# A weight-streaming decoder layer: token load in one transfer, last weight slab in two pieces, small stores issued earlier, and a shorter final root correction

### What does this kernel compute?

```python
def rmsnorm(x, g):
    y = xf * lax.rsqrt(jnp.mean(xf * xf, axis=-1, keepdims=True) + EPS)
    return (y * g).astype(x.dtype)

h = rmsnorm(x, norm_attn_g); z = h @ w_in          # 2048 -> 3072 + 512 + 64 + 1024 + 4096
c_kv = rmsnorm(c_kv, kv_norm_g)                    # also an output: kv latent, and rotary keys
merged = sigmoid(gA) * (attention @ w_attn_out) + sigmoid(gB) * (pooling @ w_pool_out)
x = x + merged @ w_o
x = x + conv_ffn(rmsnorm(x, norm_ffn_g))           # 2048 -> 2 x 5632 -> 2048, w_down last
y = rmsnorm(x, norm_final_g)                       # the last step
```

### What does the change do?

1. The tokens come in one transfer that SyncE issues ahead of everything else; all four groups of the gain scaling wait for it. The small gain vector is issued by ScalarE's queue instead of SyncE's.
2. The last slab comes in two pieces of 512 KB, and TensorE waits for each half.
3. The stores of `out_kv`, `out_kr`, `out_pool` and `out_conv` no longer wait for the last slab's landing: SyncE issues them right behind it. `out_kv` is read from a new tile `kv_own` that GpSimd copies out of `c_t`, and lies in one run for each partition.
4. For the final root ScalarE delivers r = sqrt(v)/2 (scale 0.25/D and a bias of eps/4), and VectorE computes 1/(r + (v/4)/r): v/4 and 1/r first, then one multiply-add, then a reciprocal. That is one correction step in four instructions instead of five. The norm ahead of the up-projection uses the form of `inverse_root` with one operation less (`one_column`).

```diff
         c_t = sb("c_t", [P, RT, ALL])
+        kv_own = sb("kv_own", [P, RT, TOK])
         kr_t = sb("kr_t", [DR + TOK, ALL])
...
-        x_in = [sem(f"x_in{i}") for i in range(4)]
+        x_in = sem("x_in")
         gain_in, vec_in, cst_in, hist_in, rows_sem = (sem(n) for n in ("gain_in", "vec_in", "cst_in", "hist_in", "rows_in"))
...
         raw_full = [sem(f"raw_full{s}") for s in range(RING)]
-        last_full = [sem(f"last_full{i}") for i in range(KK)]
+        last_full = [sem(f"last_full{i}") for i in range(2)]
         slab_used = sem("slab_used")
...
             sem(n) for n in ("kvsq_done", "kv_var", "kv_root", "c_done", "ctok_tr", "ctok_done"))
-        kr_done, rot_done, one_hot_done = sem("kr_done"), sem("rot_done"), sem("one_hot_done")
+        kr_done, kv_own_done, one_hot_done = sem("kr_done"), sem("kv_own_done"), sem("one_hot_done")
         z_taken, z_added, tr_done, dve_taken, act_taken = (
...
         ysq_done, y_gain, y_sum, y_root, y_rstd = (sem(n) for n in ("ysq_done", "y_gain", "y_sum", "y_root", "y_rstd"))
-        y_ready_a, y_ready_v = sem("y_ready_a"), sem("y_ready_v")
+        y_ready_a, y_ready_v, quarter_done = sem("y_ready_a"), sem("y_ready_v"), sem("quarter_done")
         v_step, p_step = sem("dve_step"), sem("pool_step")
...
         def _(sp):
-            sp.dma_start(vec[:, 0:KD], vecs[:, 0:KD]).then_inc(gain_in, 16)
+            sp.dma_start(xT[:, :, :], x_all).then_inc(x_in, 16)
             for g in range(NSLAB):
-                for i in range(4):
-                    if g == X_AT[i]:
-                        sp.dma_start(xT[:, 4 * i:4 * i + 4, :], x_all[:, 4 * i:4 * i + 4, :]).then_inc(x_in[i], 16)
                 if g == X_AT[3]:
...
                 if g == LAST:
-                    for i in range(KK):
-                        at = slice(i * CHUNK, (i + 1) * CHUNK)
+                    for i in range(2):
+                        at = slice(i * SLAB // 2, (i + 1) * SLAB // 2)
                         sp.dma_start(raw[slot_of(g)][:, at], slabs[g, :, at]).then_inc(last_full[i], 16)
...
                     sp.dma_start(g_row[:, :], g_final).then_inc(x1_in, 16)
-            for i in range(KK):
-                sp.wait_ge(last_full[i], 16)
-            sp.wait_ge(c_done, RT)
-            sp.dma_start(kv_out, c_t[:, :, TOK_IN_ALL:]).then_inc(out_done, 16)
+            sp.wait_ge(kv_own_done, 1)
+            sp.dma_start(kv_out, kv_own[:, :, :]).then_inc(out_done, 16)
             sp.wait_ge(kr_done, 1)
...
+            pool.wait_ge(c_done, RT)
+            nc.gpsimd.tensor_copy(kv_own[:, :, :], c_t[:, :, TOK_IN_ALL:]).then_inc(kv_own_done, 1)
+
             for n in range(8):
...
+            act.dma_start(vec[:, 0:KD], vecs[:, 0:KD]).then_inc(gain_in, 16)
             act.wait_ge(ones_done, 1)
...
             act.wait_ge(y_sum, 1)
-            root(ss[0:ROWS, 13:14], ps[0:ROWS, 7, 0:1], D, ROWS).then_inc(y_root, 1)
+            act.wait_ge(quarter_done, 1)
+            nc.scalar.activation(ss[0:ROWS, 13:14], ps[0:ROWS, 7, 0:1], ACT.Sqrt, bias=ss[0:ROWS, 12:13], scale=0.25 / D
+                                 ).then_inc(y_root, 1)
             act.wait_ge(y_rstd, 1)
...
             def tokens(i):
-                dve.wait_ge(x_in[i], 16)
+                dve.wait_ge(x_in, 16)
                 for k in range(4 * i, 4 * i + 4):
...
                     dve.wait_ge(n2_root, 1)
-                    inverse_root(rs2[0:ROWS, :], ss[0:ROWS, 5:6], ss[0:ROWS, 7:8], ss[0:ROWS, 6:7], D, ps[0:ROWS, 7, 0:1]
-                                 ).then_inc(rs2_done, 1)
-
-            dve.wait_ge(y_sum, 1)
+                    inverse_root(rs2[0:ROWS, :], ss[0:ROWS, 5:6], ss[0:ROWS, 7:8], ss[0:ROWS, 6:7], D, ps[0:ROWS, 7, 0:1],
+                                 True).then_inc(rs2_done, 1)
+
+
+            nc.vector.tensor_scalar(ss[0:ROWS, 12:13], const("eps", 1, ROWS), 0.25, None, ALU.mult).then_inc(quarter_done, 1)
             dve.wait_ge(y_root, 1)
-            inverse_root(ss[0:ROWS, 15:16], ss[0:ROWS, 13:14], ss[0:ROWS, 7:8], ss[0:ROWS, 6:7], D, ps[0:ROWS, 7, 0:1], True
-                         ).then_inc(y_rstd, 1)
+            own.add(nc.vector.tensor_scalar(ss[0:ROWS, 7:8], ps[0:ROWS, 7, 0:1], 0.25 / D, 0.25 * EPS, ALU.mult, ALU.add))
+            own.add(nc.vector.reciprocal(ss[0:ROWS, 6:7], ss[0:ROWS, 13:14]))
+            own.wait()
+            own.add(nc.vector.scalar_tensor_tensor(ss[0:ROWS, 6:7], ss[0:ROWS, 6:7], ss[0:ROWS, 7:8], ss[0:ROWS, 13:14],
+                                                   ALU.mult, ALU.add))
+            own.wait()
+            nc.vector.reciprocal(ss[0:ROWS, 15:16], ss[0:ROWS, 6:7]).then_inc(y_rstd, 1)
             dve.wait_ge(y_rstd, 1)
...
                     if g == LAST:
-                        pe.wait_ge(last_full[kk], 16)
+                        pe.wait_ge(last_full[2 * kk // KK], 16)
                     if name in BY_K:
...
                                   w[:, kk * CHUNK:(kk + 1) * CHUNK], q == 0 and kk < 2,
```

### Where does the old version spend its time?

How to read it: one execution, slowest core, us unless ns; L and a number is a source line. 1 busy time by engine, 2 the same in 40 slices (tenths; PEclk the granted TensorE clock), 3 DMA queues, 4 the chain that set the end, 5 groups by cost and what they waited for, 6 DMA issues and landing times.

```text
span 807.7 us, 8390 instructions; the slowest of 8 cores (805.5 to 807.7 us)
## 1 busy us (share of the span) xinstructions
PE 619.2 (77%) x3395; PEld 278.0 (34%) x3395; DVE 67.1 (8%) x180; ACT 85.9 (11%) x178; POOL 66.0 (8%) x177
## 2 busy tenths in 40 slices
PE   4898988899999986766676876776767767656664
PEld 3464333334443352243322222222222224334332
DVE  2514100010110000000000000000000000000000
ACT  2001112022222110000110000000000000000000
POOL 4000100030000000000011101111101110000000
PEclk9999999999999999999999999999999999999999
DMA  8999999999999999999999999999999999999996
GB/s 260 337 321 340 342 338 338 347 330 338 338 335 342 318 343 347 338 344 336 334 344 340 345 334 334 343 344 339 338 342 338 341 341 339 339 333 337 343 341 171
DMA packets 40212, 268.42 MB, mean 332 GB/s; under 512 B 5859, under 2 KB 6957, under 8 KB 8301
## 3 DMA queue, kind: packets, MB, share of 16 engines
q1 hardware_dynamic: 39098, 265.30, 97.5%
q0 software_dynamic: 736, 2.36, 0.9%
q10 hardware_dynamic: 340, 0.22, 0.1%
HBM read 267.20 MB, written 0.65 MB: 332 GB/s over the span
## 4 chain that ended last, share of the span: by engine, by line
DMA 97%; PE 1%; SPq 1%; issue 1%; DVE 0%; ACT 0%; DVEq 0%
DMA raw<-in_slabs 97%; PE ps L920 1%; SPq L347 0%; SPq L360 0%; SPq L353 0%; SPq L349 0%; ACT z_cos L678 0%; SPq L343 0%; DVEq L168 0%; DVE x L911 0%; ACT token_sums L497 0%; DVE token_sums L708 0%; DVE token_sums L695 0%; DVE token_sums L714 0%; DVE token_sums L704 0%
## 5 line engine op out<-in xcount | busy, mean ns | idle before, releaser
L920 PE MATMUL ps<-raw,h 128*42 128x512 f32 x704 | 170.2, 602 | 78.3 <-DMA raw<-in_slabs 74.8
L920 PE MATMUL ps<-raw,h_own 128*42 128x512 f32 (+1 forms) x512 | 119.2, 598 | 7.7 <-DMA raw<-in_slabs 7.7
L920 PE MATMUL ps<-raw,hid 128*42 128x256 f32 x704 | 85.9, 387 | 46.9 <-DMA raw<-in_slabs 46.9
L920 PEld LDWEIGHTS ps<-raw,h 128*42 128x42 f32 x704 | 43.8, 118 | 186.0 <-issue 159.5
L920 PEld LDWEIGHTS ps<-raw,hid 128*42 128x42 f32 x704 | 49.9, 119 | 81.8 <-issue 64.0
L494 ACT ACTIVATE z_sb<-ps,rstd_rows 106x512 f32<-106x512 f32 (+1 forms) x38 | 26.1, 687 | 318.1 <-PE ps L920 318.1
L920 PEld LDWEIGHTS ps<-both_groups,z_sb 106*128 106x128 f32 (+1 forms) x352 | 42.7, 191 | 30.5 <-issue 30.4
L920 PEld LDWEIGHTS ps<-raw,h_own 128*42 128x42 f32 (+1 forms) x512 | 29.4, 119 | 68.7 <-issue 65.1
L920 PE MATMUL ps<-both_groups,z_sb 106*128 106x42 f32 (+1 forms) x352 | 47.5, 285 | 0.0
L920 PE MATMUL ps<-h,raw 128*128 128x264 f32 (+1 forms) x160 | 37.0, 418 | 10.4 <-DMA raw<-in_slabs 10.4
L920 PE MATMUL ps<-raw,merged 128*42 128x256 f32 x256 | 30.9, 381 | 16.5 <-DMA raw<-in_slabs 16.5
(11 more groups left out here) (195 smaller groups left out, 324.2 us busy)
## 6 DMA issues: line engine op xcount, KB each, us to landing
raw<-in_slabs SPq DMA_DIRECT2D x248, 1024.0 KB, 12.3
xT<-in_x_all SPq DMA_DIRECT2D x4, 528.0 KB, 12.3
raw<-in_slabs SPq DMA_DIRECT2D x4, 256.0 KB, 9.8
raw<-in_slabs SPq DMA_DIRECT2D x1, 512.0 KB, 11.4
cst<-in_consts SPq DMA_DIRECT2D x1, 418.0 KB, 16.4
x<-in_x_tok SPq DMA_DIRECT2D x2, 168.0 KB
out_y<-x ACTq DMA_DIRECT2D x2, 84.0 KB
out_y<-x SPq DMA_DIRECT2D x2, 84.0 KB
```

The lines of the kernel that those rows point to most:

```text
L920: return nc.tensor.matmul(out, lhs, rhs, start=start, stop=stop, skip_group_check=True)
```

### What were the times without the change?

| what | before |
|---|---|
| time, median of 3 (lowest to highest) | 810.4 us (809.25 to 810.93) |
| the profiled execution's own time | 809.45 us |
| its span on the slowest core | 807.7 us (cores: 805.5 to 807.7) |
| PE / PEld busy | 619.2 us (77%) / 278.0 us (34%) |
| DVE / ACT / POOL busy | 67.1 / 85.9 / 66.0 us |
| bytes moved, mean rate | 268.42 MB, 332 GB/s |
| share of the SyncE queue's packets in 16 engines' span | 97.5% |
| chain that ended last, by engine | DMA 97%, PE 1%, SPq 1%, issue 1% |

### Did it help?

New time over old: 1.0042, so close to no change.

The changed kernel takes 813.51 us (median of 8 executions, 812.4 to 815.25) against 810.39 us before: ratio 1.0042, 95% interval 1.0029 to 1.0054. It is 0.4% slower, outside the predicted range. Executions in which a die was disturbed are left out of the ratios.

The account below looks back on a forecast made before the run. The prediction took the slab stream to bound the kernel. Gains of 0.8 us at the start, 0.2 us from the root and 0.1 us from the stores summed to 1.1 us, giving 809.3 us, range 807.6 to 811.1 us.

Parts of the forecast that it names:

- the first matmuls start later, but the ring covers that: Kernel start: all tokens stand before slab 0, delaying the first matmuls; the ring covers this, with no loss in the sum.
- the kernel is bound by its slab stream: Whole kernel: transfers are 97% of the chain that ended last; only queue filling and work behind the last landing matter.
- The gain at the start: Queue from 2 to 6 us: one long-row transfer first wins 0.8 us, about half of up to 1.6 us.
- The end: Behind the last slab's landing: 0.2 us from the root and at most 0.1 us from the small stores.
- the halves: Last slab in two pieces: TensorE would reach 800.60 us, ahead of its end at 800.75 us, so no cost.
- the root: Final root at the end: it loses one VectorE operation, worth 0.2 us.
- the early stores: Small stores between 799.68 and 803.72 us, in the final norm's shadow: moving them ahead gives 0.1 us at most.
- The strongest way to end slower: Stores hold back the last slab's second half, 0.9 us; later keys' matmuls fill the ring, 2 us: 812.2 us.
- slower by over 0.2%: Whole kernel's time: the outcome slower than before by more than the 0.2% bound, given chance 0.11.

Follow-up runs that it names:

- only the head changed: Kernel before with only the tokens in one transfer first and the gain vector through ScalarE's queue; 814.39 us, ratio 1.0047.
- the head put back: Changed kernel with tokens again in four pieces between the first slabs and the gain vector through SyncE, end still changed; 809.79 us, ratio 0.9995.

### Why was the prediction wrong?

**Main cause of the measured outcome.** The tokens, 2.1 MB, now stand ahead of slab 0, and TensorE's first matmul moved from 10.70 to 14.85 us (means of 8 cores, against the same kernel with only the tokens put back in four pieces between the first slabs, which took 809.79 us). TensorE's granted clock falls to 0.81 at 23 to 26 us in the changed kernel (at 16 to 22 us with the tokens put back) and, but for some 6 us near 0.5 in the stretch from 38 to 52 us, stays there until about 185 us; the mean clocks of nearly all executions, of before as of after, show this state (near 0.955). At that clock TensorE and not the weight stream is the chain from its first matmul to 276 us at the earliest and 339 us at the latest, by core. So 4.15 us at the start became 3.7 us at the end (813.51 us). A wait that held the first matmul back to 19.32 us, 8.62 us later, with the transfers of the kernel before, cost 8.2 us (818.03 us). With the tokens loaded as zeros the clock stays at 1.00 in that burst, and the late start costs 0.5 us, which is inside the noise (808.36 against 807.88 us).

**The step that failed: the first matmuls start later, but the ring covers that.** The ring of 12 slabs covers a late TensorE only for the transfers, for as long as there are free slots, and only if TensorE can catch up afterwards. It could not: on core 4 of the changed kernel it was busy without a break from 90 to 330 us, where at the full clock before it had stood idle for 9.5 us between 100 and 180 us alone. SyncE waited 77.7 us for it, and from 90 to 100 us the queue carried 224 instead of 338 GB/s. At the full clock it does catch up: with zero tokens and the late start SyncE waited only 0.6 to 10.1 us for it.

**The premise that the kernel is bound by its slab stream, because transfers are 97% of the chain.** True for the slowest core of the profile that was read; on the other seven it was 75% to 92%, and core 7 had TensorE in the chain from its first matmul to 104 us. And that profile was an exception: it had a clock of 0.98 to 0.99 on all eight cores, while in the 33 other executions of before whose clocks are on record no core stood above 0.960, but for one pair of cores in three of them. With the tokens put back in four pieces, at that clock, the matmuls on slabs alone were 34% of the chain of core 0 and the slab transfers 61%. Even the page of before held a warning: PE at 8 or 9 tenths in slices 2 to 14. At 0.81, 8 tenths of matmuls would fill the slice (0.8 / 0.81, an estimate that takes all of their time to go with the clock). The Trainium skill, page "TensorE: Matmul & The Clock Gate", section "Seeing it yourself", states a peak-current limiter that takes the whole die to 13/16 of TensorE's clock, 1.95 GHz, once three of its cores run dense matmuls, and that zeroed inputs run unthrottled. By that rule the traces agree in the level and in the zeros: 0.81 from 28 to 34 us with the real tokens, 1.00 in the same stretch with zero tokens. They differ in the whole die and in the certainty: pairs of cores kept 0.984 to 0.993 beside cores of their die at 0.947 to 0.958, and in the profile of before all eight stood at 1.00 through that stretch.

**The gain at the start: 0.8 us predicted from one transfer with long rows, about 0.1 us measured.** On core 4, from 2 to 4 us the rate rose from 208 to 299 GB/s, but it fell from 203 to 195 and from 299 to 271 GB/s in the next two windows. Over the first 20 us it was 261 against 259 GB/s: 0.04 MB more, 0.1 us. So the one transfer in front moved the slow spots of the start about and did not remove them; what causes them stays open.

**The end: 0.3 us predicted, right for the halves and the root.** The last slab in two halves cost nothing: on core 4 the last 32 matmuls again ran 3.67 us without a gap. The shorter root took 0.25 us off the way from the last matmul to the issue of `y` (2.97 to 2.72 us), as predicted with 0.2 us. For the early stores at most 0.1 us was predicted; SyncE's wait for the landing of `y` fell from 2.6 to 2.3 us (means of 8 cores), but with the old end and only the head changed it was 2.4 us, so a gain from the early stores is not shown. Timed together, with the tokens put back, these parts gave 809.79 against 810.32 us, ratio 0.9995 (0.9985 to 1.0004): too small to be told from nothing.

**The strongest way to end slower** named the ring running full after the later start of the keys' matmuls, with 2 us, next to 0.9 us for a second half of the last slab held back by the stores. The first was what happened, with 3.7 us; the second did not. The mechanism was thus seen and held for unlikely: 0.11 stood on slower by over 0.2%. What was missing was the clock that makes it the usual case.

### What carries over to other kernels?

A ring gives slack to the transfers, not to the engine that reads it. Before work is moved ahead of an engine's first instruction, sum that engine's work over the stretch in which it is busy at 8 or 9 tenths, at the clock that it is usually granted, not at that of one profile. If it comes out near the stream's own time, a later start counts nearly in full (here 3.7 us of 4.15 us, and 8.2 us of 8.62 us). Look at the clocks of several executions, and at the chains of all cores: kernels with the same head can have different chains at nearly the same time (here 75% to 97% DMA in the profile at 0.98 to 0.99, and 58% to 65% with the head put back near 0.95; medians 810.39 and 809.79 us).

### What did the runs show of the hardware?

- With real tokens TensorE's granted clock fell to 0.81, between its two levels of 1.2 and 2.4 GHz, within its first burst of 128-column matmuls, after having stood at 1.00. The fall came later when the burst began later: at 16 to 22 us with first matmuls at 9.7 to 11.8 us, at 23 to 26 us with 14.2 to 15.3 us, at 28 to 29 us with 18.2 to 20.3 us. With zero tokens, the same instructions kept 1.00 there.
- In the changed kernel the clock rose from 0.81 at 184 to 188 us, although core 4's TensorE was busy for all of the time from 180 to 250 us. What brings it back stays open.
- Its fall to the lower level is another thing: before, core 4 idled from 34.7 to 38.7 us and then ran at 0.50 from 40 to 42 us.
- Which cores keep the full clock is decided from execution to execution, and in twos: cores 4 and 5 in one of eight executions of the changed kernel (0.988 and 0.992; spans 802.8 and 802.9 us, where cores 0 to 3 took 810 to 812 us), cores 6 and 7 or 4 and 5 in two of eight executions with the later start, and cores 2 and 3, 6 and 7, or 0 and 1 in three of before. What decides it stays open.
- At the reduced clock the kernel before loses little (near 0.955: 810.3 us; the one profiled execution at 0.98 to 0.99: 809.45 us; by the zero tokens 1.9 us with the same head, 809.79 against 807.88 us), so its time alone does not betray that its chain runs through TensorE.
